# A decoder layer's mixer: memory-pair steps placed between the compressed-key blocks, and another layout of small rows and weight homes

### What does this kernel compute?

```python
x = layer_norm(ALPHA * x + 0.5 * swiglu_ffn(x, ffn1_w_in, ffn1_w_down), ln1_g, ln1_b)
mix = hybrid_mixer(x, ...)        # the part that the change touches
x = layer_norm(ALPHA * x + mix, ln2_g, ln2_b)
x = layer_norm(ALPHA * x + 0.5 * swiglu_ffn(x, ffn2_w_in, ffn2_w_down), ln3_g, ln3_b)

# hybrid_mixer, cut: three attentions from one projection, merged by gates
c_q, c_kv, k_pe, fq, fk, fv, f_logit, mq, gates = split(x @ w_in)
q  = rms_norm(c_q) @ mla_w_uq           # rotary on 32 of each head's 96
kv = rms_norm(c_kv) @ mla_w_ukv         # rotary on k_pe, shared by the heads
o_mla = causal_attention(q, k, v)                          # 8 heads, 4 pairs
o_fox = causal_attention(fq, fk, fv, cumsum(log_sigmoid(f_logit + b)))   # 8 heads, 4 pairs
o_mem = softmax(mq @ mk.T * 128 ** -0.5) @ mv              # 4 heads, 2 pairs, 256 memory tokens
mix = (g0 * (o_mla @ w0) + g1 * (o_fox @ w1) + g2 * (o_mem @ w2)) @ w_out
```

### Which lines change?

The steps L0, T0, V0, L1, T1 and V1 of the two memory pairs move from between ssk and uK0 to between ckv0 and uq. The low part cklo is made at uq and in craw's place, the query's rotation and the forget sums move from V1 to uK0, and the preparing of kf and uK0 is tied to other steps. The small rows (csq, rk, ckhi, q_sb, cq_sb and others) get overlapping addresses. The homes of weights are opened in smaller groups: M_FREE, E_FREE and F_FREE each have a wait of their own in the queue in place of one at E_FREE; k has four homes for a while, u and v stay until fv_3.

```diff
-STEPS = ["cq", "mq", "turn2", "g0_0", "mqF", "turn3", "g0_1", "fq", "ckv0", "cqF", "ckv1", "ssq", "fqF", "kf", "ssk", "L0", "uq", "L1",
-         "g1_0", "T0", "uqF", "V0", "T1", "g1_1", "V1", "uK0", "uK1", "uK2", "uK3", "uV0", "uV1", "uV2", "uV3",
...
+STEPS = ["cq", "mq", "turn2", "g0_0", "mqF", "turn3", "g0_1", "fq", "ckv0", "L0", "cqF", "ckv1", "L1", "ssq", "T0",
+         "fqF", "V0", "kf", "T1", "ssk", "V1", "uq", "g1_0", "uqF", "g1_1", "uK0", "uK1", "uK2", "uK3", "uV0", "uV1",
...
-PREPARE = {"turn3": "ckv1", "ckv0": "kf", "T0": "uK0", "uV3": "fk0",
+PREPARE = {"turn3": "ckv1", "ckv1": "kf", "ssk": "uK0", "uV3": "fk0",
...
-        csq = at("csq", [P, KKV, S], F32, 169)
-        rk = at("rk", [P, S], F32, 171)
-        ckhi = at("ckhi", [P, KKV, S], F32R, 169)
-        cklo = at("cklo", [P, KKV, S], F32R, 173)
-        q_sb = at("q_sb", [P, NB], F32, 177)
+        csq = at("csq", [P, KKV, S], F32, 175)
+        rk = at("rk", [P, S], F32, 169)
+        ckhi = at("ckhi", [P, KKV, S], F32R, 175)
+        cklo = at("cklo", [P, KKV, S], F32R, 165)
+        q_sb = at("q_sb", [P, NB], F32, 179)
...
-        raw_at |= {f"k{i}": 40 + 4 * i for i in range(2)} | {"v0": 122, "u0": 128}
+        raw_at |= {f"k{i}": (40, 44, 32, 36)[i] for i in range(4)} | {"v0": 122, "u0": 128}
...
-        K_FREE, V_FREE = USED["cq"] + 1, USED["cq"] + 15
-        A_FIRST, K_LAST = USED["cq"] + 24, USED["g1_0"]
-        E_FREE, A_FREE, X_FREE, P_FREE = USED["uK0"] + 24, USED["uK0"] + 34, USED["fv_3"] + 24, USED["a2"]
+        K_FREE, V_FREE = USED["cq"] + 1, USED["cq"] + 14
+        A_FIRST, K_LAST = USED["cq"] + 23, USED["fk0"]
+        M_FREE, E_FREE, F_FREE = USED["uK0"] + 2, USED["uK0"] + 15, USED["uK0"] + 18
+        A_FREE, X_FREE, P_FREE = USED["uK0"] + 30, USED["fv_3"] + 26, USED["a2"]
...
-            if n < USED["cq"] or n >= E_FREE:
+            if n < USED["cq"]:
                 places += named("e", 6)
-            elif n < USED["ckv0"]:
-                places += named("e", 4)
+            else:
+                places += ["e3"]
+            if USED["cq"] <= n < USED["ckv0"]:
+                places += ["e0", "e1", "e2", "e4"]
+            if n >= E_FREE:
+                places += ["e2", "e4", "e5"]
+            if n >= F_FREE:
+                places += ["e0", "e1"]
             if K_FREE <= n < K_LAST:
-                places += named("k", 2)
-            if USED["cq"] <= n < USED["fv_0"]:
+                places += named("k", 4 if n >= A_FIRST else 2)
+            if USED["cq"] <= n <= USED["fv_3"]:
                 places += named("u", 1)
-            if V_FREE <= n < USED["fv_0"]:
+            if V_FREE <= n <= USED["fv_3"]:
                 places += named("v", 1)
...
-            if E_FREE <= n < USED["a0"]:
+            if M_FREE <= n < USED["a0"]:
                 places += named("m", 2)
...
+                elif n == M_FREE:
+                    sp.wait_ge(pv_done, 2)
                 elif n == E_FREE:
-
-                    sp.wait_ge(pv_done, 2)
                     wait_emptied(sp, "uV3")
+                elif n == F_FREE:
                     sp.wait_ge(rot, 8)
                     sp.wait_ge(f_rows, 16 * 4)
                     sp.wait_ge(k_rope, 16)
...
-            pool.wait_ge(w_used, K_LAST)
-            pool.dma_start(Kfox[NOPE + 1:NOPE + 2, :, :], ones_in[None]).then_inc(f_rows, 16)
-            pool.dma_start(Qfox[NOPE:NOPE + 1, :, :], ones_in[None, :, 0:OWN]).then_inc(f_rows, 16)
             pool.wait_ge(rot, 4)
...
+            pool.wait_ge(w_used, K_LAST)
+            pool.dma_start(Kfox[NOPE + 1:NOPE + 2, :, :], ones_in[None]).then_inc(f_rows, 16)
+            pool.dma_start(Qfox[NOPE:NOPE + 1, :, :], ones_in[None, :, 0:OWN]).then_inc(f_rows, 16)
...
-                elif st == "g1_0":
+                elif st == "uq":
                     dve.wait_ge(ck_hi, 1)
                     rest(cklo[:], craw[:], ckhi[:]).then_inc(ck_lo, 1)
                 elif st == "V1":
...
                     rotate(kf[R, :], rtmp[R, :], sines[R, :], cosines[R, :], 0)
+                elif st == "uK0":
                     wait_emptied(dve, "uqF")
                     rotate(Qmla[R, :, :], rtmp[R, :].rearrange("p (h q) -> p h q", q=OWN),
...
```

More of the change, by code:

```diff
@@ L71 @@
 PAIRS = [("mem", 0), ("mem", 1)] + [("mla", p) for p in range(4)] + [("fox", p) for p in range(4)]
-STEPS = ["cq", "mq", "turn2", "g0_0", "mqF", "turn3", "g0_1", "fq", "ckv0", "cqF", "ckv1", "ssq", "fqF", "kf", "ssk", "L0", "uq", "L1",
[4 rows of a table removed]
-PREPARE = {"turn3": "ckv1", "ckv0": "kf", "T0": "uK0", "uV3": "fk0", "L4": "fk1", "L5": "fk2", "T5": "fk3", "fk2": "fv_0", "fk3": "fv_1",
+STEPS = ["cq", "mq", "turn2", "g0_0", "mqF", "turn3", "g0_1", "fq", "ckv0", "L0", "cqF", "ckv1", "L1", "ssq", "T0",
[4 rows of a table added]
+PREPARE = {"turn3": "ckv1", "ckv1": "kf", "ssk": "uK0", "uV3": "fk0", "L4": "fk1", "L5": "fk2", "T5": "fk3", "fk2": "fv_0", "fk3": "fv_1",
            "L6": "fv_2", "L7": "fv_3"}
@@ L275, in layer_program @@
         craw = at("craw", [P, KKV, S], F32, 165)
-        csq = at("csq", [P, KKV, S], F32, 169)
-        rk = at("rk", [P, S], F32, 171)
-        ckhi = at("ckhi", [P, KKV, S], F32R, 169)
-        cklo = at("cklo", [P, KKV, S], F32R, 173)
-        q_sb = at("q_sb", [P, NB], F32, 177)
[L281 to L285, removed]
+        csq = at("csq", [P, KKV, S], F32, 175)
[3 more added lines that the diff above has]
+        q_sb = at("q_sb", [P, NB], F32, 179)
+        uq_sb = at("uq_sb", [P, HEADS * QK_MLA // 2], F32, 179)
+        cq_sb = at("cq_sb", [P, QL], F32, 181)
+        cT = at("cT", [P, KQ, OWN], F32, 182.5)
+        cTsq = at("cTsq", [P, KQ, OWN], F32, 181)
+        rq = at("rq", [P, OWN], F32, 183.25)
         ln2 = [at(f"ln2_{i}", [P, NB], F32, 155 + 2 * i) for i in range(2)]
@@ L354, in raw_places, with oldest @@
             return places
-        def oldest(choice, taken, since):
-            last = {c: max([m for m, p in taken.items() if p == c and m >= since(c)], default=-1) for c in choice}
+        def oldest(choice, taken):
+            last = {c: max([m for m, p in taken.items() if p == c], default=-1) for c in choice}
             best = min(choice, key=lambda c: last[c])
@@ L362, in layer_program @@
         FIRST = 4
-        again = {"e": E_FREE, "a": A_FREE}
         raw_place, raw_before, raw_lap = {}, {}, {}
         for n in range(len(FROM)):
-            raw_place[n], raw_before[n] = oldest(raw_places(n), raw_place,
-                                                 lambda c: again.get(c[0], 0) if n >= USED["uK0"] else 0)
+            raw_place[n], raw_before[n] = oldest(raw_places(n), raw_place)
             raw_lap[n] = sum(raw_place[m] == raw_place[n] for m in range(FIRST, n + 1))
@@ L373, in layer_program @@
             else:
-                hi_place[n], hi_before[n] = oldest(range(4 if n < USED["cq"] else 2), hi_place, lambda c: 0)
+                hi_place[n], hi_before[n] = oldest(range(4 if n < USED["cq"] else 2), hi_place)
         ps = ctx.enter_context(nc.psum_tensor("ps", [P, 8, NB], F32))
```

### What does the profiler show before the change?

One profiled execution on the slowest core, in us unless ns is written; L12 is line 12 of the kernel. 1 busy time (PEld: TensorE's weight loads), 2 busy tenths in 40 slices (PEclk: granted clock), 3 DMA queues, 4 the chain that ended last, 5 costly groups with the idle time before them and its releaser, 6 DMA issues.

```text
span 632.5 us, 8114 instructions; the slowest of 8 cores (623.6 to 632.5 us)
## 1 busy us (share of the span) xinstructions
PE 611.4 (97%) x2933; PEld 442.2 (70%) x2933; DVE 147.0 (23%) x226; ACT 181.5 (29%) x272; POOL 177.8 (28%) x94
## 2 busy tenths in 40 slices
PE   7999999999999999999999999998999999979994
PEld 5888888888888888888888877475655775433421
DVE  3312000040000000311111128635754244020001
ACT  4423232223242222332223321234526322111010
POOL 0364455444554434344444440000010000010000
PEclk9999999999999999999999999999899999979997
DMA  7996333323333322264651331899669996999993
GB/s 197 322 306 244 101 120 117 130 99 129 105 101 99 101 98 88 81 167 166 169 197 34 99 101 33 277 303 324 221 198 274 333 342 218 303 306 315 336 314 138
DMA packets 38069, 120.28 MB, mean 190 GB/s; under 512 B 5008, under 2 KB 8224, under 8 KB 38032
## 3 DMA queue, kind: packets, MB, share of 16 engines
q1 hardware_dynamic: 36432, 116.73, 57.0%
q0 software_dynamic: 944, 2.40, 1.6%
q10 hardware_dynamic: 656, 0.66, 0.6%
HBM read 118.96 MB, written 0.26 MB: 188 GB/s over the span
## 4 chain that ended last, share of the span: by engine, by line
PE 86%; DMA 5%; DVE 3%; issue 2%; SPq 1%; ACT 1%; POOL 0%; ACTq 0%; DVEq 0%; POOLq 0%
PE ps L1111 46%; PE ps L1186 18%; PE ps L1129 11%; DMA raw_s<-weights 5%; PE ps L1318 4%; PE ps L1168 2%; PE ps L1139 2%; SPq L501 1%; PE ps L1346 1%; PE ps L1356 1%; PE ps L1387 1%; PE ps L1193 1%; DVE rk L963 1%; POOL wlo_r L543 0%; DVE Vmla L995 0%
## 5 line engine op out<-in xcount | busy, mean ns | idle before, releaser
L1111 PE MATMUL ps<-xhi,whi 128*128 128x512 f32 x352 | 138.0, 392 | 2.2 <-DVE wlo_s L836 2.2
L1111 PE MATMUL ps<-xlo,whi 128*128 128x512 f32 x352 | 137.5, 391 | 0.0
L543 POOL TENSOR_TENSOR wlo_s<-raw_s,whi 128x1024 fp32r<-128x1024 f32 x26 | 62.1, 2397 | 83.9 <-ACT whi L584 83.4
L1111 PEld LDWEIGHTS ps<-xhi,whi 128*128 128x128 f32 x352 | 66.3, 188 | 18.4 <-issue 4.9
L543 POOL TENSOR_TENSOR wlo_e<-raw_e,whi 128x1024 fp32r<-128x1024 f32 x24 | 57.3, 2396 | 68.3 <-ACT whi L584 68.2
L1111 PEld LDWEIGHTS ps<-xlo,whi 128*128 128x128 f32 x352 | 66.4, 189 | 13.3
L886 DVE SCALAR_TENSOR_TENSOR h<-silu,ps 128x512 f32<-128x512 f32 x22 | 15.1, 688 | 218.7 <-PE ps L1111 208.1
L543 POOL TENSOR_TENSOR wlo_r<-raw_r,whi 128x1024 fp32r<-128x1024 f32 x20 | 47.8, 2395 | 53.8 <-ACT whi L584 53.5
L1111 PE MATMUL ps<-xhi,wlo_s 128*128 128x512 f32 x160 | 62.8, 392 | 0.0
L1186 PE MATMUL ps<-whi,hhi 128*128 128x512 f32 x176 | 54.5, 391 | 0.3 <-POOL wlo_r L543 0.3
L1186 PE MATMUL ps<-whi,hlo 128*128 128x512 f32 x176 | 54.2, 389 | 0.0
(11 more groups left out here) (313 smaller groups left out, 825.5 us busy)
## 6 DMA issues: line engine op xcount, KB each, us to landing
raw_s<-weights SPq DMA_DIRECT2D x56, 512.0 KB, 8.4
raw_e<-weights SPq DMA_DIRECT2D x46, 512.0 KB, 9.5
raw_r<-weights SPq DMA_DIRECT2D x39, 512.0 KB, 8.8
raw_a<-weights SPq DMA_DIRECT2D x14, 512.0 KB, 14.0
raw_q<-weights SPq DMA_DIRECT2D x13, 512.0 KB, 10.9
raw_x<-weights SPq DMA_DIRECT2D x11, 512.0 KB, 8.9
raw_a<-weights SPq DMA_DIRECT2D x7, 384.0 KB, 14.7
xstage<-xT SPq DMA_DIRECT2D x8, 256.0 KB, 7.6
```

Of the source, the lines that this page charges most:

```text
L543: nc.gpsimd.tensor_tensor(parts_of(n)[1][:], RAW[raw_place[n]][:], parts_of(n)[0][:].bitcast(F32), ALU.subtract).then_inc(w_lo_pool, 1)
L1111: ins = mm(ps[:, bank, 0:width], weights_of(w, P)[:, k, :], xp[:, k, :], start=k == 0 and i == 0, stop=k == KD - 1 and i == 2)
```

### How long did it take before?

| what | value |
|---|---|
| time, median of 3 runs | 640.71 us (640.52 to 640.78) |
| profiled execution: its own time | 634.86 us |
| its span, slowest core | 632.5 us (all cores 623.6 to 632.5) |
| TensorE busy | 611.4 us, 97% of the span |
| VectorE, ScalarE, GpSimd busy | 147.0, 181.5, 177.8 us |
| chain that ended last | PE 86%, DMA 5%, DVE 3% |
| DMA | 120.28 MB, mean 190 GB/s |

### What happened to the run time?

Slower: a run takes 0.94% more time than it did.

The changed kernel takes 648.26 us (median), the kernel before 640.88 us in the same comparison: ratio 1.0094, 95% interval 1.0059 to 1.013, so it is slower by about 6 us. The medians are over all executions and the ratios over the undisturbed ones, which is why these medians stand 7.4 us apart: two of the changed kernel's six executions took 667.83 and 687.61 us, with cores of one die at a lower clock than in the others. The profiled execution of the changed kernel took 647.19 us, its slowest core 645.1 us.

The account below looks back on a forecast made before the run. TensorE was taken to set the pace in the mixer, and the weight stream to decide the rest: uK0 about 3.5 us later, about 3 us paid back, sum +0.5 to +1 us, giving 641.4 us, range 638.4 to 644.6.

Parts of the forecast that it names:

- The waits that go: In the mixer, TensorE's waits around the memory pairs go: 2.4 us, 1.8 for normalised logits and 0.6 for their transpose's copy.
- The wait at V0: In the mixer, V0 waits about 4 us for ScalarE's copy of T0: a 6.7 us chain against 2.7 us of matrix work.
- The escape: At V0, the table is changed off the path, so the wait is shorter and the kernel ends near 638.5 us.
- The start of uK0: At the mixer's uK0, a start about 3.5 us later than before, from waits added less waits removed.
- another 2 us of waits: Ahead of uK0, 2 us from VectorE's row of reciprocal, two low parts, rotation and cklo, with less matrix work in front.
- The payback by the weight stream: Two more blocks of room, 1.6 us each, let the weight stream end about 3 us earlier relative to TensorE.

### Why was the prediction wrong?

**The main cause.** The change makes the kernel slower by 0.9%, about 6 us, because TensorE now waits 3.87 us at V0 (the first memory pair's product with the values) for ScalarE's copy of the turned probabilities, and runs a stretch at half clock at the end of that wait or just behind it. With V0 moved behind kf and nothing else altered, wait and stretch went, the second feed-forward block started 5 us earlier, and the kernel took 641.64 us, 1.0026 of the kernel before (interval 0.998 to 1.0072), where the whole change is at 1.0094. With the new order of steps on the old homes and queue waits the kernel took 647.25 us, as much as the whole change.

**The waits that go: right for the larger one.** The prediction took away the waits around the memory pairs, 1.8 us for normalised logits and 0.6 for the copy of the turned probabilities. The first went to nothing on the slowest core. The second is the one that grew to 3.87 us, which the prediction entered as a wait of its own.

**The wait at V0: right.** The prediction said about 4 us, from two squares, kf's low part, the maximum, the exponential, the change of table (1.28 us) and the copy. It measured 3.87 us, and the timelines of VectorE and ScalarE show that order. The escape that the prediction named, a table changed off the path, did not come: the 1.28 us stand between L1's exponential and the copy.

**The start of uK0 (the first expanding block): too small.** The prediction said about 3.5 us later, with another 2 us of waits behind V0's, where the trace has 2.8 us (1.13 at V1, 1.46 for the compressed keys' low part, 0.2 for the turned query). Against cores of the kernel before without a stretch of half clock there it was 6.2 us (40.9 after ckv0's start against 34.7). The waits alone are 6.7 us (5.0, 1.5, 0.2) less 2.35 that went, so 4.3 us, close to the forecast. What the sum put at nothing is the price of the wait on the clock: kf's 24 matmuls took 7.14 instead of 5.68 us on the slowest core, since their start lay in the stretch at half clock. Waits and clock make 5.8 of the 6.2 us. Half of the cores of the kernel before already paid such a stretch behind their own waits (uK0 at 36.2 to 37.7 us), so by the medians of the eight cores the second feed-forward block starts 5.2 us later (148.8 against 143.7 and 143.6 in the two profiles of the kernel before).

**The payback by the weight stream: this step failed.** The prediction read in the first profile of the kernel before that TensorE waits for weights at the end, and let two more homes for weight blocks give about 3 us back, so that 3.5 us became 0.5 to 1. What came back on the cores that set the time was nothing. In that one execution no core was at 0.81 (lowest mean clock 0.984). Timed 13 times more, the kernel before had in 12 runs cores with a mean clock of 0.976 or less and spans of 634 us or more; the one run without them took 632.65 us. Profiled again, it had the second block at a granted clock of 0.81 on all cores: 71.9 to 73.7 us, and no wait for weights. There TensorE is slower than the stream with either set of homes, so a stream that is further ahead is worth nothing: the changed kernel's cores at 0.81 take 72.4 to 73.5 us for the block, and the delay in the mixer goes through to the end whole. That is 5.2 us of the 6; what the rest is was not settled. On cores at full rate the payback is there: their block takes 61.4 to 61.9 us with the change, against 61.9 to 66.8 us before. They do not set the time. The prediction also took 17.4 us for all of the queue's waits for the value blocks; with those for homes they were 24.6 us, and they fell only to 21.6, while a new wait of 27.0 us for V1 came in.

The Trainium skill, page "TensorE: Matmul & The Clock Gate", part 1, tells of a peak-current limit that sets the clock to 13/16 for a whole die. The 0.81 of the traces agrees with it; the reach does not, for in the changed kernel's profile cores 0 and 1 were at 0.81 and cores 2 and 3 of their die at full rate.

**A rival that fell.** That the homes alone bring on the 0.81 is ruled out: it is in the kernel before, on all eight cores of its second profile, and in the kernel with the new order on the old homes.

**What the prediction did not see.** The homes have a cost of their own. With them alone, in the old order, the kernel took 648.69 us (1.0139 of the kernel before, interval 1.0033 to 1.0245): the broadcast of the rotated key rows lands after 10 us in place of 5, and TensorE waits 3.4 us for it at the first latent pair (2.6 to 4.4 us over the cores). In the whole change the broadcast is as slow (9.7 to 12.2 us), but it is issued 0.75 us before uK0 starts and not 4.1 us after, as in the old order, and the wait is 0.6 us on one core and none on the others. So the two halves do not add. With V0 behind kf, where uK0 is early again, no core waits for it either. What decides which cores fall to 0.81, and when, was not settled.

### What carries over to other kernels?

A step moved into the shadow of a long block helps only if what feeds it also has its turn on the other engines: look at what stands ahead of it in each engine's own order, a change of table among it, and put the consumer one long block later. Before a gain is counted in a stage, look at whether the profiled execution is like the timed ones there: 634.86 us against a median of 640.71 us was the sign that it was not. A wait of some microseconds on TensorE should be priced with the clock behind it: here 1.5 us on top of 3.9.

### What did the runs show of the hardware?

- TensorE's granted clock has a value of 0.81 besides full and half rate. On core 0 of the changed kernel the block began at 565 us, the 0.81 at 574 us, and it stayed to the block's end. It came on pairs of cores (0 and 1, 6 and 7 in that profile; 2 and 3 with V0 behind kf) or on all eight (the new order on the old homes, the second profile of the kernel before). It makes the block 72 to 74 us, where full rate and weights in time make it 61 to 62 us.
- With a wait of 3.87 us on TensorE came a stretch at half clock on all eight cores of the changed kernel; with the 1.75 us wait and 0.6 us behind it, in the kernel before, one came on four of the eight in either profile; with waits of 0.9 and 0.5 us, with V0 behind kf, on none.
- One 512 KB broadcast on GpSimd's queue moved its first packet 1.2 us after issue and landed after 4.7 to 6.7 us where the weight queue fell silent within 2.5 us (kernel before, both profiles). Where the weight queue went on for 5 us or more, the first packet moved after 3.9 to 5.2 us, and it landed after 9.3 to 12.2 us with the new homes and 8.4 to 10.5 us with the new order on the old ones.
